# A hybrid decoder step on eight cores: key tiles and requests dealt anew among the cores, with another order of programs

### What does this kernel compute?

```python
# D_MODEL 2048, SEQ 512 prompt tokens; 8 requests x 4 new tokens, each with 2048 cached keys in 16 pages of 128
q, k, v, u, g_attn, g_pool = split(rms_norm(x, norm_g) @ w_in)      # 2048 x 8192
z = q @ k.T / 8 + bias                                              # strictly causal
a = exp(log_sigmoid(z) + sum of log_sigmoid(-z) over later keys)    # stick-breaking, 16 heads x 64
a_out = (a @ v) @ w_attn_proj ; pool = window_means(u) @ w_pool * pool_scale
h = x + (sigmoid(g_attn) * a_out + sigmoid(g_pool) * pool) @ w_out
y = h + (silu(gate) * up) @ w_down      # gate, up = rms_norm(h) @ w_gate_up, 2048 x 11264
# prompt rows see the prompt; the rows of a request see its pages (k_cache[page_table]) and its own new keys
```

### Which lines change?

A group of cached pages is a property of the role (`s.GP`, 1 for "many" and 2 for the others) in place of a constant. "many" gets 88 rows and two requests, two buffers for the scores of samples, and units placed by another rule; `o_x` moves to where the pages lay. Three parts of 56 rows have two tiles and two requests, two of 64 rows three tiles and none, two of 64 rows four tiles and none. Cores 0 to 7 now run many, three, two, three, two, four, two, four. The role number is loaded once, and comparisons nest so that each program but the first in memory is reached by one taken jump.

```diff
-GP = 2
-GROUPS = NPAGE // GP
...
+        s.GP = group
+        s.GROUPS = NPAGE // group
+        s.SAMPLE_BUFFERS = 2 if group == 1 else 1
...
         s.SCORE_AFTER = [AT_FIRST + int(every * u) for u in range(s.AT_UNITS)]
+        if not s.HALVES:
+            sampled = [sum(kind != PROMPT for kind, _ in s.AT_ORDER[:u]) for u in range(s.AT_UNITS)]
+            s.SCORE_AFTER = [AT_FIRST + int(every * n) - (kind == PROMPT) for n, (kind, _) in zip(sampled, s.AT_ORDER)]
+            assert s.SCORE_AFTER == sorted(set(s.SCORE_AFTER))
...
-        return [v for v in range(u) if (s.kind_of(v) == PROMPT) == (s.kind_of(u) == PROMPT)]
-MANY = 92
-ROLES = [Role("many", MANY, P, 1, False, 3.2, 5, 4, 3, 3), Role("two", 56, 2 * P, 2, True, 2.5, 6, 2, 5, 3),
-         Role("one", 60, 3 * P, 1, True, 2.5, 6, 2, 5, 3), Role("none", 64, 4 * P, 0, True, 5, 6, 2, 5, 3)]
-ROLE_OF = [0, 1, 1, 2, 2, 2, 3, 3]
+        return [v for v in range(u) if (s.kind_of(v) == PROMPT) == (s.kind_of(u) == PROMPT) and s.buffer(v) == s.buffer(u)]
+    def buffer(s, u):
+        return 0 if s.kind_of(u) == PROMPT else sum(s.kind_of(v) != PROMPT for v in range(u)) % s.SAMPLE_BUFFERS
+ROLES = [Role("four", 64, 4 * P, 0, 2, True, 5, 6, 2, 5, 3), Role("three", 64, 3 * P, 0, 2, True, 5, 6, 2, 5, 3),
+         Role("many", 88, P, 2, 1, False, 2.5, 5, 4, 3, 3), Role("two", 56, 2 * P, 2, 2, True, 2.5, 6, 2, 5, 3)]
+ROLE_OF = [2, 3, 3, 3, 1, 1, 0, 0]
...
-SEAT = [0, 3, 1, 6, 2, 7, 4, 5]
+SEAT = [0, 4, 1, 5, 2, 6, 3, 7]
...
-            z_of = lambda u: (mem.z_p if of_prompt(u) else mem.z_s)[0:s.u_rows(u), 0:s.u_width(u)]
+            z_of = lambda u: (mem.z_p if of_prompt(u) else mem.z_s[s.buffer(u)])[0:s.u_rows(u), 0:s.u_width(u)]
...
-        def by_role(engine, k, first=0):
-            if first == len(ROLES) - 1:
-                by_part[first][k](engine)
-                return
-            with engine.If(engine.value_load(a["role"]) == first):
-                by_part[first][k](engine)
-            with engine.Else():
-                by_role(engine, k, first + 1)
+        def by_role(engine, k):
+            role = engine.value_load(a["role"])
+            def choose(last):
+                if last == 0:
+                    by_part[0][k](engine)
+                    return
+                with engine.If(role < last):
+                    choose(last - 1)
+                with engine.Else():
+                    by_part[last][k](engine)
+            choose(len(ROLES) - 1)
```

More of the change, by code:

```diff
@@ L131, with __init__ @@
 class Role:
-    def __init__(s, name, own, seq, requests, halves, every, raw, parts, ahead, ahead_v):
+    def __init__(s, name, own, seq, requests, group, halves, every, raw, parts, ahead, ahead_v):
         s.name, s.OWN, s.SEQ, s.REQ = name, own, seq, requests
+        s.GP = group
+        s.GROUPS = NPAGE // group
+        s.SAMPLE_BUFFERS = 2 if group == 1 else 1
         s.NS = NT * requests
@@ L174, in __init__ @@
         s.P_UNITS = PAIRS if s.HALVES else PAIRS // 2
-        prompt, sample = [(PROMPT, i) for i in range(s.P_UNITS)], [(NEW, 0)] + [(CACHE, g) for g in range(GROUPS)]
-        share = len(prompt) / GROUPS
+        prompt, sample = [(PROMPT, i) for i in range(s.P_UNITS)], [(NEW, 0)] + [(CACHE, g) for g in range(s.GROUPS)]
+        share = len(prompt) / s.GROUPS
         s.AT_ORDER = sample[:1] + [u for i, one in enumerate(sample[1:])
@@ L183, in __init__ @@
         s.SCORE_AFTER = [AT_FIRST + int(every * u) for u in range(s.AT_UNITS)]
+        if not s.HALVES:
+            sampled = [sum(kind != PROMPT for kind, _ in s.AT_ORDER[:u]) for u in range(s.AT_UNITS)]
+            s.SCORE_AFTER = [AT_FIRST + int(every * n) - (kind == PROMPT) for n, (kind, _) in zip(sampled, s.AT_ORDER)]
+            assert s.SCORE_AFTER == sorted(set(s.SCORE_AFTER))
         s.APPLY_CACHE = [min([m + 1 for m in s.SCORE_AFTER if m + 1 >= s.SCORE_AFTER[s.AT[CACHE, g]] + APPLY]
-                             + [s.SCORE_AFTER[s.AT[CACHE, g]] + APPLY + 1]) for g in range(GROUPS if s.REQ else 0)]
+                             + [s.SCORE_AFTER[s.AT[CACHE, g]] + APPLY + 1]) for g in range(s.GROUPS if s.REQ else 0)]
         s.HALF_PARTS = s.P_UNITS // 2
@@ L206, in ring @@
         if s.REQ:
-            pages_used = [(scored(CACHE, GROUPS - 1), always)] * 2 * s.REQ + [(s.APPLY_CACHE[-1] + 1, always)] * 2 * s.REQ
+            pages_used = [(scored(CACHE, s.GROUPS - 1), always)] * 2 * s.REQ + [(s.APPLY_CACHE[-1] + 1, always)] * 2 * s.REQ
             page_slots = [(-1, K_END)] * (IN_PAGES + 4 * (s.REQ - 1))
@@ L314, in u_width @@
     def u_width(s, u):
-        return {NEW: s.NS, CACHE: GP * PAGE, PROMPT: s.SEQ if s.HALVES else COL}[s.kind_of(u)]
+        return {NEW: s.NS, CACHE: s.GP * PAGE, PROMPT: s.SEQ if s.HALVES else COL}[s.kind_of(u)]
     def u_rows(s, u):
@@ L411, in landing @@
             return [(f"raw{i}", chunk, F32) for i in range(count[0] - n, count[0])]
-        held = max(s.REQ, 1) * GP
+        held = max(s.REQ, 1) * s.GP
         pages = [("kc", [P, held, AW], F32), ("vc", [P, held, AW], F32), ("z_p", [P, COL], F32), ("sum_p", [P, COL], F32)]
@@ L456, in __init__ @@
             (("u_nat", [P, PW], F32), ("u_ext", [P, PT, s.UW], F32), ("win_a", [P, PT, s.UW], F32), ("win_b", [P, PT, s.UW], F32),
-             *[pad("win", s.WIN_PAD)] * (s.WIN_PAD > 0), ("soft", [P, COL], F32), ("z_s", [P, GP * PAGE], F32), ("sum_s", [P, GP * PAGE], F32), ("wT_s", [P, GP * PAGE], F32)),
+             *[pad("win", s.WIN_PAD)] * (s.WIN_PAD > 0), ("soft", [P, COL], F32), *[(f"{name}{i}", [P, s.GP * PAGE], F32) for name in ("z_s", "sum_s") for i in range(s.SAMPLE_BUFFERS)], ("wT_s", [P, s.GP * PAGE], F32)),
             () if s.HALVES else (both("pool_x", PT),), [(f"sq{i}", [P, KC, s.TOK], F32) for i in range(2)], late,
             landing(3) + [pad("soft", 4 * PW + 3 * 4 * PT * s.UW + s.WIN_PAD - 3 * CHUNK_BYTES)] + landing(1) if s.HALVES else [pad("gated", 4 * COL * 4)] + landing(3))
-        (self.u_nat, self.u_ext, self.win_a, self.win_b, *_, self.soft, self.z_s, self.sum_s, self.wT_s) = u_turn
+        (self.u_nat, self.u_ext, self.win_a, self.win_b, *more) = u_turn
+        self.wT_s, self.sum_s, self.z_s = more[-1], more[-1 - s.SAMPLE_BUFFERS:-1], more[-1 - 2 * s.SAMPLE_BUFFERS:-1 - s.SAMPLE_BUFFERS]
+        self.soft = more[-2 - 2 * s.SAMPLE_BUFFERS]
         self.nat, self.hsq, self.silu, self.hid = nats[:-2], nats[-2:], late[0:2], late[2:4]
         under_kT = [("under_kT", [P, PAIRS, s.SEQ], F32)]
-        in_kT = landing(2) if s.HALVES else [pad("sample", 148192 - 148064)] + landing(3)
+        in_kT = landing(2) if s.HALVES else [pad("sample", s.kv_bytes() - 8 * KD * s.ROWS)] + landing(3)
         (self.kT, self.v, self.kTs, self.vs), (self.x_raw,), after, under_v, more_pair, in_kT = region(
@@ L468, in __init__ @@
             (("x_raw", [P, KD, s.TOK], F32),), [both("mix_x", KD), both("h_x", KD)] + (
-                landing(s.kv_slots()) if s.HALVES else [both("o_x", PAIRS)]),
+                landing(s.kv_slots()) if s.HALVES else []),
             [pad("kT", 4 * PAIRS * s.SEQ)] + list(in_values) if s.HALVES else (),
@@ L475, in __init__ @@
         self.mix_x, self.h_x, *late_kv = after
-        self.o_x, self.pool_x = (self.oT, self.pooled) if s.HALVES else (late_kv[0], pool_x[0])
+        self.pool_x = self.pooled if s.HALVES else pool_x[0]
         gates = [("ga", [s.ROWS, D], F32), ("gp", [s.ROWS, D], F32)]
@@ L480, in __init__ @@
         if s.HALVES:
+            self.o_x = self.oT
             first_slots, second_slots = landing(4), landing(s.X_SECOND)
@@ L495, in __init__ @@
         else:
-            at_pages, (self.x_own, self.h, self.act_x, self.y), early = region(
+            at_pages, (self.x_own, self.h, self.act_x, self.y), (_, self.o_x), early = region(
                 pages + [("hold", [P, s.P_UNITS, COL], F32)] + merged[:2] + gates,
                 merged[2:] + [both("act_x", FT), ("y", [s.ROWS, D], F32)],
+                [pad("cache", 4 * 2 * held * AW), both("o_x", PAIRS)],
                 [pad("pages", 4 * (2 * held * AW + 2 * COL + s.P_UNITS * COL))] + landing(6))
@@ L601, in programs @@
             of_prompt = lambda u: s.kind_of(u) == PROMPT
-            z_of = lambda u: (mem.z_p if of_prompt(u) else mem.z_s)[0:s.u_rows(u), 0:s.u_width(u)]
-            sums_of = lambda u: (mem.sum_p if of_prompt(u) else mem.sum_s)[0:s.u_rows(u), 0:s.u_width(u)]
+            z_of = lambda u: (mem.z_p if of_prompt(u) else mem.z_s[s.buffer(u)])[0:s.u_rows(u), 0:s.u_width(u)]
+            sums_of = lambda u: (mem.sum_p if of_prompt(u) else mem.sum_s[s.buffer(u)])[0:s.u_rows(u), 0:s.u_width(u)]
             wT_of = lambda u: {PROMPT: mem.hold[s.AT_ORDER[u][1] % len(mem.hold)], CACHE: mem.wT_s, NEW: mem.wT_n}[s.kind_of(u)]
@@ L614, in programs @@
             G_PARTS = 2 if s.HALVES else 1
-            pages_of = lambda r: slice(r * GP, (r + 1) * GP)
+            pages_of = lambda r: slice(r * s.GP, (r + 1) * s.GP)
```

(26 more changed lines are left out.)

### Where does the old version spend its time?

The page is one execution under the profiler, slowest core; times in us unless marked ns, Lnnn a source line. Parts: engine busy times, 40 slices in busy tenths (PEclk is TensorE's granted clock), DMA queues, the critical chain, the costliest instruction groups (busy, mean ns, idle before and its releaser), DMA issues.

```text
span 851.9 us, 7889 instructions; the slowest of 8 cores (810.9 to 851.9 us)
## 1 busy us (share of the span) xinstructions
PE 654.3 (77%) x3095; PEld 247.6 (29%) x3095; DVE 199.2 (23%) x319; ACT 185.5 (22%) x319; POOL 65.7 (8%) x82
## 2 busy tenths in 40 slices
PE   3799999889996998967596766677677776776764
PEld 1356455455543444422131111111111111111110
DVE  0452621645645442152120000000000000000000
ACT  1543421545552442231031010011000100000000
POOL 0550000021231220000000000000000000000000
PEclk9899999989998999979699999999999999999998
DMA  2998996566797999999999999999999999999995
GB/s 73 309 332 285 299 286 226 167 176 238 247 324 261 324 340 318 338 311 344 311 342 326 335 331 341 326 334 331 337 336 334 339 327 344 326 342 324 345 322 185
DMA packets 72270, 256.33 MB, mean 301 GB/s; under 512 B 8281, under 2 KB 10457, under 8 KB 72080
## 3 DMA queue, kind: packets, MB, share of 16 engines
q1 hardware_dynamic: 67184, 238.08, 84.8%
q0 software_dynamic: 5024, 17.49, 6.3%
HBM read 254.41 MB, written 1.17 MB: 300 GB/s over the span
## 4 chain that ended last, share of the span: by engine, by line
DMA 56%; PE 28%; DVE 7%; issue 3%; SPq 2%; ACT 2%; POOL 0%; DVEq 0%; ACTq 0%
DMA one_raw<-weights 46%; PE ps L717 14%; PE ps L797 10%; DMA one_vc<-cache_v,one_index_v 3%; DMA one_x_own<-x_own 3%; DMA one_psc<-pool_scale 2%; DVE one_w_lo L1339 2%; DMA one_x_raw<-xT 2%; PE ps L765 1%; DMA one_kc<-cache_k,one_index_k 1%; SPq L681 1%; PE ps L944 1%; DVE one_nat L1451 1%; ACT one_w_hi L1021 1%; PE ps L883 1%
## 5 line engine op out<-in xcount | busy, mean ns | idle before, releaser
L797 PE MATMUL ps<-one_raw,one_h_x 128*64 128x512 f32 x704 | 188.6, 621 | 77.2 <-DMA one_raw<-weights 77.0
L797 PE MATMUL ps<-one_raw,one_act_x 128*64 128x512 f32 x352 | 96.2, 627 | 40.6 <-DMA one_raw<-weights 40.4
L717 PE MATMUL ps<-one_w_hi,one_xb_hi 128*128 128x512 f32 (+1 forms) x224 | 96.0, 429 | 12.4 <-DVE one_w_lo L1339 11.3
L797 PEld LDWEIGHTS ps<-one_raw,one_h_x 128*64 128x64 f32 x704 | 36.3, 135 | 220.8 <-DMA one_raw<-weights 213.7
L717 PE MATMUL ps<-one_w_hi,one_xb_lo 128*128 128x512 f32 (+1 forms) x224 | 90.1, 402 | 0.0
L717 PE MATMUL ps<-one_w_lo,one_xb_hi 128*128 128x512 f32 (+1 forms) x224 | 90.0, 402 | 0.0
L797 PE MATMUL ps<-one_raw,one_xq 128*64 128x512 f32 x320 | 78.5, 610 | 1.9 <-DMA one_raw<-weights 1.9
L1339 DVE TENSOR_TENSOR one_w_lo<-one_raw,one_w_hi 128x1024 fp32r<-128x1024 f32 x47 | 57.4, 1224 | 61.6 <-ACT one_w_hi L1021 61.5
L1021 ACT CAST one_w_hi<-one_raw 128x1024 fp32r<-128x1024 f32 x47 | 49.0, 1043 | 52.7 <-PE ps L765 32.7
L717 PEld LDWEIGHTS ps<-one_w_hi,one_xb_hi 128*128 128x128 f32 (+1 forms) x224 | 41.8, 187 | 44.5 <-DVE one_w_lo L1339 18.9
L797 PEld LDWEIGHTS ps<-one_raw,one_act_x 128*64 128x64 f32 x352 | 17.7, 136 | 118.3 <-DMA one_raw<-weights 118.3
(11 more groups left out here) (172 smaller groups left out, 458.6 us busy)
## 6 DMA issues: line engine op xcount, KB each, us to landing
one_raw<-weights SPq DMA_DIRECT2D x443, 512.0 KB, 18.6
one_x_raw<-xT SPq DMA_DIRECT2D x7, 388.0 KB, 13.9
one_raw<-weights SPq DMA_DIRECT2D x2, 256.0 KB, 4.8
one_psc<-pool_scale SPq DMA_DIRECT2D x1, 512.0 KB, 17.6
one_x_own<-x_own SPq DMA_DIRECT2D x1, 512.0 KB, 21.3
y<-one_y SPq DMA_DIRECT2D x4, 128.0 KB, 13.2
one_const<-const SPq DMA_DIRECT2D x1, 410.5 KB, 12.4
one_x_raw<-xT SPq DMA_DIRECT2D x2, 194.0 KB, 4.3
```

Of the source, the lines that this page charges most:

```text
L717: mm = nc.tensor.matmul(out, x, w[:, k, :], start=start and i == 0, stop=stop and i == 2)
L797: mm = nc.tensor.matmul(bank(i)[k * s.ROWS:(k + 1) * s.ROWS, :], operand(i)[:, at, 0:s.ROWS], raw(n)[:, k, :], start=j == 0, stop=kt >= BL ...
```

### How fast was the old version?

| of the profiled execution | core 0, "many" | core 2, "two" | core 6, "one" |
|---|---|---|---|
| rows, key tiles, requests | 92 + 4, 1, 1 | 56 + 8, 2, 2 | 60 + 4, 3, 1 |
| MB moved by DMA | 255.16 | 272.08 | 256.33 |
| PE busy share | 90% | 75% | 77% |
| VectorE busy share | 77% | 23% | 23% |
| DMA share from 120 to 360 us, in stretches of 60 | 0.88, 0.65, 0.83, 0.93 | 0.89, 0.91, 1.01, 0.91 | 0.63, 0.76, 0.92, 1.00 |
| idle DMA time in them, worked out | 43 us | 17 us | 41 us |
| DMA share and GB/s from 420 to 500 us | 1.00, 334 | 1.00, 333 | 1.00, 335 |

### Did it help?

The kernel now needs 6.7% more time.

The changed kernel takes 924.24 us (median of 4, 912.63 to 932.75) against 857.92 us before: the ratio is 1.067 with a 95% interval of 1.051 to 1.084, so it is slower. The ratio compares fast runs alone, here 912.63 and 916.47 us; in the two others core 0 ended at 930.2 and 931.0 us. The profiled execution took 912.63 us.

A forecast was written before the change was run, and what follows sets the result against it. The slowest core, core 0 with two requests, was to bound the kernel by bytes over rate plus idle transfer time: 819.7 + 50 + 6 - 30 = 846 us, plus 2 us for execution beyond that core, 848 us, range 838 to 865.

The forecast's parts named there:

- The slow cores of before: Cores with three key tiles and one request (core 6: 851.9 us) vanish; unchanged "two" cores end about 833 to 836 us.
- The second request's 17 MB: On core 0, fetching a second request's pages adds 17 MB at 334 GB/s, 50 us.
- The start, one jump later: Core 0's program starts one jump later, with DMA less busy in the first 20 us: about 6 us added.
- The gathers fill 25 to 35 us: On core 0, gathers every two and a half chunks fill 25 to 35 us of 43 us idle transfer time.
- the sum: Core 0's predicted end: 819.7 + 50 + 6 - 30 = 846 us.
- The strongest way to be slower: Core 0's sixteen small rounds each wait in full, idle time stays unfilled: 878 us; slower by over 0.5% had 0.23.

### Why was the prediction wrong?

The prediction was 848 us, range 838 to 865, with faster as the likeliest; it measured 924 us, a ratio of 1.067 to the kernel before. **The main cause is that core 0 fetches its cached pages in 16 rounds, one page of each request at a time, in place of 8 rounds of two pages, and nearly every round waits for a gather that can only be issued once the single buffer is free.** With 8 rounds of two pages for both requests, and four slots less in the weight ring and one buffer for scores in place of two, the kernel took 849.4 us, 0.991 (0.987 to 0.996) of the kernel before; core 0's span went from 910.8 to 848.0 us.

Step by step:

- *The slow cores of before vanish and the rest ends near 835 us.* Right but for a few us: the three cores with two tiles and two requests ended at 837.2, 839.7 and 841.9 us, 2 to 7 us later than their like before, and those without requests at 802 us or earlier. Core 0 decides, as was said.
- *The second request's 17 MB cost 50 us at 334 GB/s, before anything is given back.* As a net cost it measured 30 us in 8 rounds (848.0 against 818.0 us with one request's pages fetched and used for both) and 32 us in 16 (910.8 against 878.8 us). Idle transfer time took 11 of the 20 us of difference in 8 rounds (20 against 31 us); what took the rest was not looked at.
- *The start, one jump later, costs 6 us.* Right for the first 20 us: core 0's DMA share there fell from 0.80 to 0.46, 6.8 us of transfer time, and its first transfer was issued at 5.3 us, not 2.2 us. But by 120 us it had moved 35.2 MB against 40.6 MB before, 16 us at 334 GB/s: from 20 to 120 us its transfers, nearly always busy in both, ran at 328 GB/s and not at 351. Why is not shown; before, core 1 issued its first transfer at 16.7 us, now at 5.4 us.
- *The gathers fill 25 to 35 us of the 43 us in which core 0's transfers stood idle.* **This step failed.** Idle transfer time did not fall to 13 us, it rose to 82 us. In the sum, +39 in place of -30: 819.7 + 50 + 6 + 39 = 915 us, against a measured span of 910.8 us. That these come so close is partly luck: the start cost 10 us more than 6, and from 740 us on core 0 moved 59 MB in 153 us of transfer time, 25 us less than at 334 GB/s (an estimate). The estimate of 25 to 35 us read idle bandwidth as room for bytes, whatever the rounds. In a round of 14.9 us core 0 moves two key pages, two value pages and two and a half chunks, 6.5 times 512 KB or 3.4 MB, which take 10.2 us at 334 GB/s; 16 times the rest would be 75 us idle (an estimate), near the 82 measured. With 8 rounds for both requests idle time fell to 20 us, 23 us below the 43 of before, and core 0 ended at 848.0 us, beside the 846 of the sum: what was priced was nearly that kernel, and not the one with 16 rounds. A program with two requests in eight rounds, every five chunks, ran with 17 us idle, and that was carried over to rounds of half the size at twice the rate, for which each gather has two and a half chunks of work to hide behind and not five.
- *The strongest way to be slower: sixteen rounds wait in full and the time is 878 us.* The mechanism was near the right one, though the wait was above all for value pages (63.7 us) and not for key pages (7.1 us), and it was priced as "the idle time is not filled"; that it could grow, by one more round of 15 us for each one added and less the work in it, was left out. Counting rounds would have given eight more at 14.9 us, 119 us of stage; the stage of value products grew by 107 us (116 to 223 us), and the span by 91 us.

The round itself is a loop: TensorE frees the value buffer, GpSimd first waits for the next score and issues two key gathers, then two value gathers, the second of which landed 12 us after its issue in the round looked at. Two parts of it were opened one at a time, in otherwise the changed kernel. With value gathers issued ahead of the key gathers, core 0 ended at 888.1 us, 23 us earlier. With two value buffers and no other change but two slots less in the ring, it ended at 873.7 us, 37 us earlier, and the wait for key pages rose from 7.1 to 23.0 us. Keys and values both in two buffers with 16 rounds was not tried, so it is open how many rounds of one page could be hidden. TensorE's clock fell in the stage as well (last section); what that adds to the 63 us was not measured apart.

How the length of a landing splits into the time to move the pages and the time of everything around it was not measured alone. The Trainium skill, "DMA: Bandwidth & Descriptors", section "Anatomy of one DMA — SWDGE (gpsimd) path", gives a DMA issued by GpSimd a fixed part of about 2.0 us and a fit of 2.0 us plus bytes over 436 GB/s; for one page of 512 KB that would be 3.2 us, an estimate from that page. The fastest page here landed after 4.1 us, the median key page after 5.7 us and the median value page after 7.7 us, beside the other gathers and the weights, so every page took longer than the estimate.

### What carries over to other kernels?

Idle transfer time in a stage is room only if what leaves it idle is not the gather itself: count the rounds, take one round's length from the trace (from one use of the buffer to the next), and ask how much work lies between freeing it and needing it again. Halving the size of a group to fit more streams into the same buffers doubles the number of rounds, and a round of half as many pages is not half as long: with both requests it took 14.9 us against 19.2 us, with one request's pages 12.1 us against 16.2 us. When memory is short, four slots less in a ring of 20 for weights cost less here than eight more rounds: that trade took 63 us off the core that ends last.

### What did the runs show of the hardware?

- GpSimd issued indirect gathers one by one, 0.94 us each in the median and 0.30 us apart, so four pages take 5 us. It did so in the program's order: the value gathers stood behind a key gather that waited for its score until 313.5 us, although the value buffer was free at 310.4 us.
- The TensorE clock followed the waits: on core 0 the mean granted clock was 0.69 and 0.68 from 240 to 300 and 300 to 360 us with 16 rounds (a mixture of the levels 1.2 and 2.4 GHz), after TensorE had stood idle in every round, and 0.90 and 0.90 with 8 rounds and the same pages. Behind a wait a matmul of 512 columns took 0.63 us (at 313.7 us in the trace), one of the same shape at 315.3 us 0.40 us.
- A program picked by nested comparisons, each with a load of its own, started late: the first transfer was issued at 2.2 us with none of them failing, 7.3 and 7.5 us with one, 12.2 to 16.7 us with two and 13.4 and 19.1 us with three, so cores with the same program differed by up to 6 us. With one load and at most one taken jump all programs issued theirs between 2.4 and 6.5 us. The two edits were not tried apart. Core 5, with the same rows, key tiles and no request, ended at 801.7 us in place of 818.1 us, and no core without requests ends last.
- From 751 us on, as core 1 was ending (772 us), core 0 moved 377 to 419 GB/s in the slices of its profile, against 318 to 345 GB/s in those from 433 to 751 us. That the one is the cause of the other was not tested.
